# Retention state of a streaming-encoder layer: the block ahead of a core's own taken as a seventh tile of the x-by-keys product, its values projected for its last 32 tokens in four column quarters

## The chip, the cores and the metric

The kernel runs on the 8 cores of one Trainium2 chip, all with the same program. Each core owns 128 of the 1024 tokens and computes what it needs of earlier tokens itself; the cores exchange nothing. The metric is the device time in microseconds of the slowest core. Lower is better.

## The reference, cut to what matters

One layer: a joint input projection, a retention group (4 heads, keys of 64, values of 128) beside a sliding-window attention group, an output projection, LayerNorm, a gated ConvFFN, LayerNorm, and a gated embedding. The change touches the retention group:

```python
q = rotary(q, pos, inv_freq, RET_QK_DIM)
k = rotary(k, pos, inv_freq, RET_QK_DIM) * (RET_QK_DIM ** -0.5)
...
scores = jnp.einsum('bnihd,bnjhd->bnhij', qc, kc) * intra_decay
y_intra = jnp.einsum('bnhij,bnjhe->bnihe', scores, vc)
kv = jnp.einsum('bnjhd,bnjhe->nbhde', kc * key_decay[:, :, None], vc)
...
_, prev = lax.scan(step, jnp.zeros(kv.shape[1:], kv.dtype), kv)
y_cross = jnp.einsum('bnihd,nbhde->bnihe', qc * query_decay[:, :, None], prev)
```

Chunks are 64 tokens. Inside a chunk the scores run both ways; earlier chunks enter by the state `prev`, the decayed sum over all earlier tokens of key times value. A core needs that state at the start of its own 128 tokens. It also needs two tokens just before its own (the halo of a convolution of width 3 further on), and for these the values of the block ahead.

## The kernel before, in words

**Names.** A core has a window of 256 tokens: the block ahead (128 tokens) and its own block (128). `PRE_T` = 6 further blocks of 128 lie before the window. `rk`, `rv`, `rq`, `rg` are the retention projections; `akv`, `aq` those of attention. Weights and x arrive in units of 1 MB (`UNIT` = 2048 columns by 128 partitions, fp32) in 14 slots of SBUF; the table `SLOT` gives each unit its slot. SyncE issues all loads in the order of `UNITS`, and each waits for the last use of the unit that held its slot before (`last_use`, L308 to L319; the issue is `load`, L325 to L330). The order around the change is rv0, rv1, xT0 to xT2, x0 to x2, then out3, out0, out1, out2 (the output projection), then the units of the FFN, which go round a ring of slots, `TURNS`.

**State of the six blocks.** Their values are never made. The state is K'V = K'(X W) = (K'X) W, so TensorE first multiplies x by the decayed keys. The steps:
1. xT0 to xT2 are split into a high part (fp32r, ScalarE, `tall_split`) and a remainder (VectorE, `tall_lo`); three products (`three`, L371 to L373: high by high, high by low, low by high) make the keys of each block t (the loop from L490, `pre_proj`).
2. VectorE rotates and decays them out of PSUM (L1171 to L1176), ScalarE copies the high part (`k_hi`, L875 on) and VectorE makes the remainder (`pre_lo`).
3. x0 to x2 hold the same six blocks, tokens on partitions; ScalarE splits them (`flat_split`), VectorE makes the remainders (`flat_lo`). All remainders, before and after, are made on VectorE.
4. For each of 8 slices k of the model width, six blocks by three products add up in one bank (L546 to L562, `kx_done`), ScalarE copies it (`take_kx`).
5. The result times the weights rv gives the state (L588 to L597, `st_done`), as matmuls of 64 weight columns, written in turn to the lower and upper half of the partitions.

**The block ahead.** Its values are projected in full with those of the own block: L459 to L470 run b = 0 (block ahead, bank 3) and b = 1 (own, bank 4), each 2 pairs of heads by 8 matmuls of 256 columns, `tokens`, L384. The attention scores stand after the first eight. Its keys come from the window's `rk` projection, are turned by TensorE (L515), decayed to `k_prev` (L1186), and `k_prev` by the values (L566 to L571, `own_done`) is the block's own part of the state. ScalarE copies it (L891 to L896), and VectorE adds it to the decayed state of the six (L1220 to L1225, `state_decay`). The halo scores (L522) and their product with the values (L585) use all 128 tokens of the block.

**Order elsewhere.** TensorE: own part of the chain is rg0, rg1, rv with scores, then the transposes of the probabilities (L477 to L486), then the six key blocks, turned keys, scores, attention output, x by keys, the state, the output projection, the FFN from L652. ScalarE: split of xT0, exponentials (L853 to L855), splits of xT1 and xT2, value copies, splits of x0 to x2, the two Silu gates, `probsT`, `k_hi`. VectorE: row maxima, remainder of xT0, normalisation, remainders of xT1, xT2, x0, key blocks with remainder of x1, then remainder of x2, sums over the output weights (L1203), their centring (L1212 to L1215, `centred_d`). TensorE's first output product (L613) waits for `centred_d`.

Of the kernel before, what the change touches and what calls it, by code (L numbers as in the profile page):

```python
# [16 lines left out]
P = 128  # L17
# [3 lines left out]
NK = MODEL // P  # L21
# [15 lines left out]
PRE_T = TOKENS // P - 2  # L37
W = 512
# [13 lines left out]
B_SDEC = B_KDEC_PRE + PRE_T * RET_HEADS  # L52
B_IDENT = B_SDEC + PAIRS
# [12 lines left out]
PREVIOUS = ["xT0", "xT1", "xT2", "x0", "x1", "x2"]  # L66
# [4 lines left out]
         "x1", "x1_hi", "x2", "x2_hi", "kx", "out3", "out0", "out1", "out2"]  # L71
# [25 lines left out]
def build(nc, lead, xw, x_units, w_units, cst_a_in, cst_q_in, cst_b_in, small_in, pos_in, conv_in, ln2, pT_in, out):  # L97
# [3 lines left out]
    with ctx:  # L101
# [46 lines left out]
        flat_hi = {f"x{j}": parts[SLOT[f"x{j}_hi"]][:, :] for j in range(3)}  # L148

# [12 lines left out]
        av, rv = sb("av", [2, P]), sb("rv", [2, RET_HEADS * RET_V])  # L162
# [7 lines left out]


# [4 lines left out]
        k_prev = sb("k_prev", [RET_HEADS * RET_QK])  # L176
# [29 lines left out]
        k_decay_pre = cst_b[:, B_KDEC_PRE:B_SDEC].rearrange("p (t h) -> p t h", t=PRE_T)  # L206
        state_decay = cst_b[:, B_SDEC:B_IDENT]
# [28 lines left out]
        def unit(u, shape, buffer=slots):  # L236
# [19 lines left out]
        rk_hi_s, rk_lo_s, xT_lo_s, x_lo_s, x_hi_s = (  # L256
            sem(n) for n in ("rk_hi", "rk_lo", "xT_lo", "x_lo", "x_hi"))
# [5 lines left out]
        kx_done, kx_s, own_done, own_s, st_done, st_s = (  # L263
            sem(n) for n in ("kx_done", "kx", "own_done", "own", "st_done", "st"))
# [41 lines left out]
        FLAT_READ = [max(k for k in range(NK) for t in range(PRE_T) if flat_block(k, t)[0] == j) + 1 for j in range(3)]  # L306

        def last_use(u):  # L308
# [7 lines left out]
                    "x": (kx_done, FLAT_READ[j % 3]), "x0_hi": (kx_done, FLAT_READ[0]), "x1_hi": (kx_done, FLAT_READ[1]),  # L316
# [7 lines left out]
        def _(sp):  # L324
            def load(u):  # L325
                if before(u):

                    sp.wait_ge(*last_use(before(u)))
                src = x_units[PREVIOUS.index(u)] if u in PREVIOUS else w_units[SHARED.index(u)]
                sp.dma_start(slots[SLOT[u]][:, :], src).then_inc(unit_in[SLOT[u]], 16)  # L330
# [35 lines left out]
        def _(pe):  # L366
# [75 lines left out]
            def att_scores():  # L442
# [11 lines left out]
                mm(bank(0)[0:GROUP * HALO, 0:2 * P].rearrange("p (g k) -> p g k", g=KV_HEADS),  # L454
# [4 lines left out]
            for b in range(2):  # L459

                if b:
                    pe.wait_ge(rot_aq, 2)
                for p in range(PAIRS):
                    wait_unit(pe, f"rv{p}")
                    toks = slice(b * P, (b + 1) * P)
                    last = tokens(bank(3 + b)[:, p * 256:(p + 1) * 256], lambda k: xT[:, k, toks],
                                  lambda k: rv_w[p][:, k, :])
                    if b == 0 and p == 0:
                        att_scores()
                last.then_inc(proj_v, 1)  # L470
# [5 lines left out]
            pe.wait_ge(cst_b_s, 16)  # L476
            for e in range(2):  # L477
                pe.wait_ge(a_prob, e + 1)
                for b in range(4):
                    last = transpose(bank(1 + e)[:, b * P:(b + 1) * P], probs[:, e, b, :])  # L480
                last.then_inc(a_pT, 1)
            pe.wait_ge(a_prob, 3)
            pe.wait_ge(v_s, 2)
            for g in range(KV_HEADS):
                last = transpose(bank(3)[:, g * 8:(g + 1) * 8], probs_h[0:GROUP * HALO, g, :], GROUP * HALO)
            last.then_inc(a_pT, 1)  # L486

# [1061 lines left out]
```

## Time and profile before

| what | us |
|---|---|
| median of the runs (lowest 255.52) | 255.69 |
| the profiled execution, its own time | 254.16 |
| its span on the slowest core (core 2) | 252.6 |
| spans of the 8 cores | 250.5 to 252.6 |
| TensorE busy on core 2 | 245.2 |
| VectorE busy | 175.1 |
| ScalarE busy | 108.8 |

The times are those of the slowest core. The profile is of one execution; its span runs from the first to the last instruction, and 1.5 us of its time lie outside it. Times in the rows below are microseconds from the start of that span on core 2. An fp32 matmul shows as two instructions, an fp32r one as one, so an "x48" of fp32 is 24 matmuls. The busy time of one matmul includes its way through the array; what it costs in a row of them is the distance from start to start.

### The profile page before, as it was taken

To read this page: it belongs to the slowest core of one execution; us is meant where nothing else is said; L and a number is where in the kernel's file an instruction comes from. 1 tells how busy PE (TensorE), PEld (TensorE's weight loads), DVE (VectorE), ACT (ScalarE), POOL (GpSimd) and SP (SyncE) were. 2 spreads that over 40 slices of the span, in tenths; PEclk is the share of its full clock that TensorE was granted. 3 is DMA by queue.
4 is the path that set the end of the run, shared out by engine and by line. 5 is a ranking of instruction groups with operands and counts; after the bars stand their busy time and mean duration, and the time that the engine had idled before them with its cause. 6 is when DMAs were issued, how large, how long until landed. Compare 5 with 4: busy or idle time off the path is not lost.

```text
span 252.6 us, 5383 instructions; the slowest of 8 cores (250.5 to 252.6 us)
## 1 busy us (share of the span) xinstructions
PE 245.2 (97%) x1844; PEld 230.8 (91%) x1844; DVE 175.1 (69%) x372; ACT 108.8 (43%) x218; POOL 3.7 (1%) x15
## 2 busy tenths in 40 slices
PE   7789999999999999999999999999999999999994
PEld 7579999789999999999999999999999999998794
DVE  0089885688859977076788568877887787787722
ACT  0223320598712117812754464455446455641221
POOL 2000010000000000000000000000000000000000
PEclk9999999999999999999999999999999999999999
DMA  4899999992045999997278799999999998900002
GB/s 130 278 348 335 341 361 334 337 330 74 0 170 180 326 311 354 333 353 278 82 287 276 230 329 291 340 329 346 340 353 332 355 327 306 344 6 0 4 0 83
DMA packets 12074, 63.99 MB, mean 253 GB/s; under 512 B 1680, under 2 KB 3344, under 8 KB 4880
## 3 DMA queue, kind: packets, MB, share of 16 engines
q1 hardware_dynamic: 10512, 61.56, 71.5%
q10 hardware_dynamic: 1536, 2.10, 2.6%
q8 instruction: 15, 0.25, 0.4%
q14 instruction: 11, 0.09, 0.1%
HBM read 62.73 MB, written 0.52 MB: 250 GB/s over the span
## 4 chain that ended last, share of the span: by engine, by line
PE 91%; DMA 4%; SPq 2%; DVE 1%; issue 1%; ACT 0%; DVEq 0%; ACTq 0%
PE bank L672 31%; PE bank L378 7%; PE bank L606 6%; PE bank L384 6%; PE bank L371 5%; PE bank L373 5%; PE bank L372 5%; DMA slot<-lead 4%; PE bank L690 4%; PE bank L681 4%; PE bank L683 4%; PE bank L759 2%; PE bank L753 2%; PE bank L752 2%; PE bank L593 1%; SPq L333 1%
## 5 line engine op out<-in xcount | busy, mean ns | idle before, releaser
L672 PEld LDWEIGHTS bank<-hT,slot 128*128 128x128 f32 x672 | 78.4, 190 | 1.8
L672 PE MATMUL bank<-hT,slot 128*128 128x130 f32 x672 | 78.8, 275 | 0.0
L1330 DVE SCALAR_TENSOR_TENSOR conv_ab<-bank,conv,conv_ab 128x128 f32<-128x128 f32 x84 | 29.4, 349 | 16.2 <-ACT conv_ab L951 11.4
L994 DVE TENSOR_TENSOR down_lo<-slot,down_hi 128x1024 fp32r<-128x1024 f32 x22 | 26.8, 1216 | 0.1
L951 ACT ACTIVATE conv_ab<-bank,conv 128x128 f32<-128x128 f32 x42 | 19.1, 455 | 14.8 <-PE bank L672 14.7
L790 ACT ACTIVATE down_hi<-slot 128x1024 fp32r<-128x1024 f32 x22 | 23.0, 1046 | 1.2 <-DMA slot<-w_units 1.2
L790 ACT ACTIVATE part<-slot 128x512 fp32r<-128x512 f32 (+1 forms) x20 | 17.5, 877 | 9.9 <-DMA slot<-lead 9.1
L963 ACT ACTIVATE conv_ab<-conv_ab 128x128 f32<-128x128 f32 x22 | 6.8, 310 | 33.4 <-DVE conv_ab L1330 33.4
L994 DVE TENSOR_TENSOR part<-slot,part 128x512 fp32r<-128x512 f32 (+1 forms) x20 | 20.1, 1005 | 0.0
L681 PE MATMUL bank<-down_hi,g_hi 128*128 128x512 f32 x44 | 19.2, 436 | 0.0
L378 PE MATMUL bank<-slot,slot 128*128 128x130 f32 x160 | 18.0, 275 | 0.0
L378 PEld LDWEIGHTS bank<-slot,slot 128*128 128x128 f32 x160 | 17.9, 191 | 0.0
L683 PE MATMUL bank<-down_lo,g_hi 128*128 128x512 f32 x44 | 17.3, 393 | 0.0
L606 PE MATMUL bank<-mixT,slot 128*128 128x130 f32 x128 | 15.1, 276 | 0.0
L606 PEld LDWEIGHTS bank<-mixT,slot 128*128 128x128 f32 x128 | 14.7, 191 | 0.2 <-issue 0.2
L384 PE MATMUL bank<-slot,slot 128*128 128x256 f32 x64 | 14.3, 382 | 0.1
L384 PEld LDWEIGHTS bank<-slot,slot 128*128 128x128 f32 x64 | 12.0, 190 | 2.2 <-issue 0.7
L690 PE MATMUL bank<-down_hi,g_lo 128*128 128x512 f32 x44 | 14.0, 394 | 0.0
L373 PE MATMUL bank<-k_hi,part 128*128 128x256 f32 x48 | 13.6, 283 | 0.0
L372 PE MATMUL bank<-k_lo,part 128*128 128x256 f32 x48 | 13.5, 282 | 0.0
L371 PE MATMUL bank<-k_hi,part 128*128 128x256 f32 x48 | 13.5, 282 | 0.0
L373 PE MATMUL bank<-part,part 128*128 128x256 f32 x48 | 13.5, 281 | 0.0
(223 smaller groups left out, 401.0 us busy)
## 6 DMA issues: line engine op xcount, KB each, us to landing
slot<-w_units SPq DMA_DIRECT2D x48, 1024.0 KB, 9.9
slot<-x_units SPq DMA_DIRECT2D x6, 1024.0 KB, 31.2
slot<-lead SPq DMA_DIRECT2D x4, 256.0 KB, 10.5
gains<-ln SPq DMA_DIRECT2D x1, 1024.0 KB, 10.5
ple_w<-w_units SPq DMA_DIRECT2D x1, 1024.0 KB, 12.7
slot<-xw ACTq DMA_DIRECT2D x3, 256.0 KB, 9.5
slot<-lead ACTq DMA_DIRECT2D x2, 256.0 KB, 10.2
slot<-lead SPq DMA_DIRECT2D x3, 128.0 KB, 3.9
```

What stands on the lines that cost most here:

```text
L371: mm(dst, a_hi, b_hi, start=first, stop=False)
L372: mm(dst, a_hi, b_lo, start=False, stop=False)
L373: return mm(dst, a_lo, b_hi, start=False, stop=last)
L378: last = mm(dst, w(k), x(k), start=k == 0, stop=k == NK - 1)
L384: last = mm(dst, x(k), w(k), start=k == 0, stop=k == NK - 1)
L606: ins = mm(bank(OUT_BANK[n])[:, i * QW:(i + 1) * QW], w[:, k, (m % 2) * P:(m % 2 + 1) * P], mixT[:, k, :], start=first and k == heads[0] a ...
L672: last = mm(dst, w[:, part, k, :], x[:, k, :], start=k == 0, stop=k == NK - 1)
L681: mm(bank(D_BANK[half]), g_hi[:, f % 4, :], down_hi[:, f % 3, cols], start=False, stop=False, skip_group_check=True)
L683: mm(bank(D_BANK[half]), g_hi[:, f % 4, :], down_lo[:, f % 3, cols], start=False, stop=False, skip_group_check=True)
L790: return A(dst, src, ACT.Copy)
L994: return V.tensor_tensor(dst, src, hi.bitcast(fp32), ALU.subtract)
L1330: last = V.scalar_tensor_tensor(out=c, in0=u, scalar=par[:, 2 - back:3 - back], in1=c, op0=ALU.mult, op1=ALU.add)
```

## The change

The block ahead joins the six as a seventh tile of step 4: its `k_prev` is split into high part and remainder like the others, the decay of the six is counted from the end of the seventh, and the separate product, its copy and its addition are gone. x is loaded for seven blocks: x0 to x2 in full and x3 of half a unit, in slot 7. The values of the block ahead are made for its last 32 tokens only: slices k of the model width are dealt to four quarters of the weight columns, so that partitions 32j to 32j+31 of bank 3 hold the sum over k = j and j + 4; the halo scores are repeated in the four quarters, and the product over 128 partitions adds them up.

Slots and loads:

```diff
-        "rk_hi": 11, "xw": 12, "xT2": 13, "x0": 0, "x1": 1, "x2": 2, "x0_hi": 3, "x1_hi": 4, "x2_hi": 5, "kx": 6, "out3": 7,
-        "out0": 8, "out1": 11, "out2": 13}
-TURNS = [0, 3, 1, 4, 2, 5, 6, 9, 10, 8]
-GATE_HI = [12, 7, 13, 11]
+        "rk_hi": 11, "xw": 12, "xT2": 13, "x0": 0, "x1": 1, "x2": 2, "x0_hi": 3, "x1_hi": 4, "x2_hi": 5, "kx": 6, "x3": 7,
+        "out3": 13, "out0": 8, "out1": 11, "out2": 0}
+TURNS = [3, 1, 4, 2, 5, 7, 6, 9, 10, 8]
+GATE_HI = [12, 13, 11, 0]
...
-            j, at = divmod((k * PRE_T + t) * P, UNIT)
+            j, at = divmod((k * KX_T + t) * P, UNIT)
```

TensorE:

```diff
-                mm(bank(0)[0:GROUP * HALO, 0:2 * P].rearrange("p (g k) -> p g k", g=KV_HEADS),
+                pe.wait_ge(silu_s, 1)
+                mm(bank(5)[0:GROUP * HALO, 0:2 * P].rearrange("p (g k) -> p g k", g=KV_HEADS),
...
-            for b in range(2):
-
-                if b:
-                    pe.wait_ge(rot_aq, 2)
...
+            for p in range(PAIRS):
+                wait_unit(pe, f"rv{p}")
+                last = tokens(bank(4)[:, p * 256:(p + 1) * 256], lambda k: xT[:, k, P:WIN], lambda k: rv_w[p][:, k, :])
+                if p == 0:
+                    att_scores()
+            last.then_inc(proj_v, 1)
+
+
+            for k0 in range(0, NK, P // TAIL):
+                for p in range(PAIRS):
+                    for j in range(P // TAIL):
+                        last = mm(bank(3)[j * TAIL:(j + 1) * TAIL, p * 256:(p + 1) * 256], xT[:, k0 + j, P - TAIL:P],
+                                  rv_w[p][:, k0 + j, :], start=k0 == 0 and p == 0, stop=k0 > 0 and p == PAIRS - 1,
+                                  skip_group_check=True)
+            last.then_inc(proj_v, 1)
...
-                elif t == 1:
-                    pe.wait_ge(a_exp, 3)
-                else:
+                elif t > 1:
                     pe.wait_ge(pre_read, t - 1)
-                pe.wait_ge(xT_lo_s, t // 2 + 1)
+                pe.wait_ge(xT_lo_s[t // 2], 1)
...
+                if t == 1:
+                    turn_probs()
...
-                last = mm(bank(2)[:, p * 2 * HALO:(p + 1) * 2 * HALO], rkT[:, p, 0:P], rqT[:, p, :, 0:HALO],
-                          start=True, stop=True)
+                for j in range(P // TAIL):
+                    last = mm(bank(2)[j * TAIL:(j + 1) * TAIL, p * 2 * HALO:(p + 1) * 2 * HALO], rkT[:, p, P - TAIL:P],
+                              rqT[:, p, :, 0:HALO], start=True, stop=True)
...
-                for t in range(PRE_T):
+                for t in range(KX_T):
...
-                        pe.wait_ge(x_lo_s, j + 1)
+                        pe.wait_ge(x_lo_s[j], 1)
...
-            pe.wait_ge(kx_s, NK - 1)
-            pe.wait_ge(kprev_s, 1)
-            for p in range(PAIRS):
-                last = mm(bank(7)[:, p * 256:(p + 1) * 256], k_prev[:, p * P:(p + 1) * P],
-                          rv[:, 0, p * 256:(p + 1) * 256], start=True, stop=True)
-            last.then_inc(own_done, 1)
```

`turn_probs` holds the ten transposes of the probabilities, which stood ahead of the first key block.

ScalarE, in its new order: the two Silu gates right after the query copies; splits of xT0 and xT1; the exponentials; the two value copies; the split of xT2; then

```diff
             for t in range(PRE_T):
                 act.wait_ge(pre_rot, t + 1)
                 copy(k_hi[:, t, :], k_pre[:, t, :]).then_inc(k_hi_s, 1)
+                if t < 3:
+                    flat_split(t)
+                if t == 0:
+                    turned_probs()
+            act.wait_ge(kprev_s, 1)
+            copy(k_prev_hi[:, :], k_prev[:, :]).then_inc(k_hi_s, 1)
+            flat_split(3)
...
-            act.wait_ge(own_done, 1)
-            for s in range(2):
-                rows = slice(s * RET_QK, (s + 1) * RET_QK)
-                last = copy(state_o[rows, :, :],
...
```

VectorE:

```diff
             tall_lo(0)
+            tall_lo(1)
             for e in range(2):
                 att_normalise(e, probs[:, e, :, :], P, 4)
...
-            tall_lo(1)
-            tall_lo(2)
-            flat_lo(0)
...
-                if t == 0:
-                    flat_lo(1)
                 if t:
                     pre_lo(t - 1)
-            pre_lo(PRE_T - 1)
+                if t == 1:
+                    tall_lo(2)
+                if t == 3:
+                    flat_lo(0)
...
-            flat_lo(2)
+            pre_lo(PRE_T - 1)
+            dve.wait_ge(k_hi_s, KX_T)
+            dve.wait_ge(kprev_s, 1)
+            split_lo(k_prev_lo[:, :], k_prev[:, :], k_prev_hi[:, :]).then_inc(k_lo_s, 1)
+
+            for j in range(1, 4):
+                flat_lo(j)
...
-            dve.wait_ge(own_s, 1)
-            for p in range(PAIRS):
-                last = V.scalar_tensor_tensor(out=state_o[:, p, :], in0=kv_front[:, p, :],
...
+            V.tensor_copy(state_o[:, :, :], kv_front).then_inc(st_s, 1)
```

The constants follow: `to_state` counts from the end of the seventh block, `state_decay` is gone, and the halo's decay holds its last 32 rows four times.

## Rows read from the trace of the kernel before

**Rows 1.** The page: busy time of the engines, and TensorE's granted clock in 40 slices.

```profile
PE 245.2 (97%) x1844; PEld 230.8 (91%) x1844; DVE 175.1 (69%) x372; ACT 108.8 (43%) x218; POOL 3.7 (1%) x15
...
PEclk9999999999999999999999999999999999999999
```

**Rows 2.** The waits of TensorE, whole span, first and last: us, times, longest.

```profile
PE bank L397 <- POOL ones_rms L1413: 1.4, 1, 1.4
...
PE bank L473 <- DVE h L1387: 0.3, 1, 0.3
```

**Rows 3.** Timeline of TensorE, 22 to 59 us: start, busy us, line, out<-in, shapes, count.

```profile
22.86 18.03 PE L378 MATMUL bank<-slot,slot 128*128 128x130 f32 x160
40.97 3.69 PE L384 MATMUL bank<-slot,slot 128*128 128x256 f32 x16
...
46.88 10.63 PE L384 MATMUL bank<-slot,slot 128*128 128x256 f32 x48
57.34 1.04 PE L473 MATMUL bank<-cst_b,probs 128*128 128x128 f32 x8
...
58.53 0.39 PE L371 MATMUL bank<-part,x_hi 128*128 128x256 f32 x1
```

**Rows 4.** Timeline of TensorE, 75.7 to 78.4 us.

```profile
75.72 0.38 PE L473 MATMUL bank<-cst_b,rkT 128*128 128x128 f32 x2
...
76.80 0.50 PE L522 MATMUL bank<-rqT,rkT 128*128 128x4 f32 x4
77.23 0.65 PE L536 MATMUL bank<-probsT,v_even 128*64 128x256 f32 x4
...
78.15 0.24 PE L540 MATMUL bank<-probsT_h,av 128*64 128x8 f32 x4
78.31 0.39 PE L371 MATMUL bank<-k_hi,part 128*128 128x256 f32 x1
```

**Rows 5.** Timeline of TensorE, 95 to 102 us.

```profile
95.54 1.03 PE L569 MATMUL bank<-rv,k_prev 128*128 128x256 f32 x4
96.40 0.38 PE L583 MATMUL bank<-score,rv 128*128 128x128 f32 x2
...
98.17 3.71 PE L593 MATMUL bank<-slot,slot 128*64 128x128 f32 x64
101.82 2.95 PE L606 MATMUL bank<-mixT,slot 128*128 128x130 f32 x24
```

**Rows 6.** Timeline of ScalarE, 46 to 61 us; in brackets idle time before and what ended it.

```profile
46.80 1.91 ACT L790 ACTIVATE x_hi<-slot 128x2048 fp32r<-128x2048 f32 x1 [11.05 <-DMA slot<-x_units]
48.70 0.37 ACT L849 ACTIVATE probs<-bank,stat 128x128 f32<-128x128 f32 x1
...
52.46 1.89 ACT L790 ACTIVATE x_hi<-slot 128x2048 fp32r<-128x2048 f32 x1
...
59.30 1.92 ACT L790 ACTIVATE part<-slot 128x2048 fp32r<-128x2048 f32 x1 [0.86 <-DMA slot<-x_units]
```

**Rows 7.** Timeline of VectorE, 48 to 100 us.

```profile
48.81 2.29 DVE L994 TENSOR_TENSOR part<-slot,x_hi 128x2048 fp32r<-128x2048 f32 x1
...
53.83 0.41 DVE L1130 TENSOR_TENSOR probs_h<-probs_h,stat 8x256 f32<-8x256 f32 x1
...
76.05 0.42 DVE L1171 TENSOR_TENSOR by_cos<-bank,k_tables 128x256 f32<-128x256 f32 x1 [1.08 <-PE bank L373]
...
79.37 2.28 DVE L994 TENSOR_TENSOR part<-slot,part 128x2048 fp32r<-128x2048 f32 x1
...
90.45 2.29 DVE L1201 TENSOR_REDUCE w_sums<-slot 128x8 f32<-128x2048 f32 x1 [1.71 <-DMA slot<-w_units]
...
95.50 4.49 DVE L1214 TENSOR_TENSOR slot<-slot,w_sum 128x2048 f32<-128x2048 f32 x2
```

**Rows 8.** Timeline of SyncE's DMA issues: those of out0 and out2.

```profile
75.95 0.33 SPq L330 DMA_DIRECT2D slot<-w_units  x1
...
76.85 0.38 SPq L330 DMA_DIRECT2D slot<-w_units  x1
```

More of the change, by code:

```diff
@@ L37 @@
 PRE_T = TOKENS // P - 2
+KX_T = PRE_T + 1
+TAIL = 32
 W = 512
@@ L65 @@
 SLOTS = 14
-PREVIOUS = ["xT0", "xT1", "xT2", "x0", "x1", "x2"]
+PREVIOUS = ["xT0", "xT1", "xT2", "x0", "x1", "x2", "x3"]
 OTHERS = ["xw", "rk_hi", "x0_hi", "x1_hi", "x2_hi", "kx"]
@@ L70 @@
 UNITS = ["rk", "xw", "rk_hi", "akv", "rq", "aq0", "aq1", "rg0", "rg1", "rv0", "rv1", "xT0", "xT1", "xT2", "x0", "x0_hi",
-         "x1", "x1_hi", "x2", "x2_hi", "kx", "out3", "out0", "out1", "out2"]
+         "x1", "x1_hi", "x2", "x2_hi", "x3", "kx", "out3", "out0", "out1", "out2"]
 LEAD = ["rk", "akv"]
@@ L148, in build @@
         flat_hi = {f"x{j}": parts[SLOT[f"x{j}_hi"]][:, :] for j in range(3)}
+        flat_hi["x3"] = parts[SLOT["x3"]][:, UNIT // 2:UNIT]
         N_TRIG = 2 * WIN + PRE_T * HALF_R
@@ L262, in build @@
             sem("a_" + n) for n in ("score", "max", "rest", "exp", "prob", "pT", "pT_s", "y", "mix"))
-        kx_done, kx_s, own_done, own_s, st_done, st_s = (
-            sem(n) for n in ("kx_done", "kx", "own_done", "own", "st_done", "st"))
+        kx_done, kx_s, st_done, st_s = (
+            sem(n) for n in ("kx_done", "kx", "st_done", "st"))
         r_y, r_sq, r_ms, r_rstd, r_mix = (sem("r_" + n) for n in ("y", "sq", "ms", "rstd", "mix"))
@@ L486, in _, with turn_probs @@
-            last.then_inc(a_pT, 1)
+            def turn_probs():
+                pe.wait_ge(cst_b_s, 16)
+                for e in range(2):
+                    pe.wait_ge(a_prob, e + 1)
+                    for b in range(4):
+                        last = transpose(bank(1 + e)[:, b * P:(b + 1) * P], probs[:, e, b, :])
+                    last.then_inc(a_pT, 1)
+                pe.wait_ge(a_prob, 3)
+                pe.wait_ge(v_s, 3)
+                for g in range(KV_HEADS):
+                    last = transpose(bank(3)[:, g * 8:(g + 1) * 8], probs_h[0:GROUP * HALO, g, :], GROUP * HALO)
+                last.then_inc(a_pT, 1)
@@ L832, in _ @@
                     swap(rq_sw, rq_raw[:, :, :].rearrange("p n t -> p (n t)"), swap_rq)
+            for j in range(2):
+                act.wait_ge(proj_rg, j + 1)
+                A(gate_r[:, 2 * j:2 * j + 2, :].rearrange("p n t -> p (n t)"), bank(5 + j)[:, 0:2 * QW], ACT.Silu)\
+                    .then_inc(silu_s, 1)
             A(newton[:, 0:1], ones_rms[:, 0:1], ACT.Exp)
@@ L837, in tall_split @@
                 split_hi(tall_hi[f"xT{j}"], f"xT{j}").then_inc(x_hi_s, 1)
-            tall_split(0)
+            for j in range(2):
+                tall_split(j)
             def flat_split(j):
-                act.wait_ge(*last_use(before(f"x{j}_hi")))
-                split_hi(flat_hi[f"x{j}"], f"x{j}").then_inc(x_hi_s, 1)
+                if j < 3:
+                    act.wait_ge(*last_use(before(f"x{j}_hi")))
+                wait_unit(act, f"x{j}")
+                src = slots[SLOT[f"x{j}"]][:, :] if j < 3 else slots[SLOT[f"x{j}"]][:, 0:UNIT // 2]
+                copy(flat_hi[f"x{j}"], src).then_inc(x_hi_s, 1)
             def exps(n, src, dst, rows, blocks):
@@ L889, in _ @@
                 take_kx(k)
-            act.wait_ge(own_done, 1)
-            for s in range(2):
-                rows = slice(s * RET_QK, (s + 1) * RET_QK)
-                last = copy(state_o[rows, :, :],
-                            bank(7).rearrange("p (n s e) -> p n s e", n=PAIRS, s=2)[rows, :, s, :])
-            last.then_inc(own_s, 1)
             act.wait_ge(l_weights, 1)
@@ L1142, in _ @@
             dve.wait_ge(a_score, 3)
-            row_max(2, bank(0)[:, 0:256], GROUP * HALO, KV_HEADS)
+            row_max(2, bank(5)[:, 0:256], GROUP * HALO, KV_HEADS)
             settle()
```

103 lines of the change are left out of this document (41 added, 62 removed).

## The prediction

> **What bounds the kernel now.** I read the shares of busy time first: TensorE is busy for 245.2 of 252.6 us, VectorE for 175.1, and TensorE's clock is granted in full in every slice [rows 1], so there is no clock to win or lose. Next come TensorE's waits. There are four groups of them, from 1.4 us for the first fill to 0.3 for a transpose near the end [rows 2]; the two between are the first x and the first weights. None lies in the stretch that the change rewrites. From the first retention values (40.97 us [rows 3]) to the output projection (101.82 [rows 5]) TensorE never stands still, so the kernel gets shorter by what TensorE sheds there, less any wait that the new order brings. The timelines of TensorE price the parts [rows 3 to 5]; those of ScalarE, VectorE and SyncE [rows 6 to 8] tell how late the other engines may be.
>
> **What TensorE sheds and takes on.** All prices are distances from start to start.
>
> *Values of the block ahead.* 48 instructions of 256 columns run from 46.88 to 57.34 [rows 3]: 0.218 us each. The block ahead had 16 matmuls, 32 instructions: -6.97 us.
>
> *Own part of the state.* Four instructions from 95.54 to 96.40 [rows 5]: -0.86 us. ScalarE's copy and VectorE's addition behind it leave too; both were covered by TensorE's next work, so they give nothing.
>
> *Seventh tile.* 144 fp32r instructions run from 78.31 [rows 4] to 95.54 [rows 5]: 17.23 / 144 = 0.120 us. Eight slices by three products are 24 more: +2.87 us.
>
> *The 32-token values.* 16 matmuls again, 32 instructions of 256 columns, but on 32 weight columns each, the quarters taken in turn. No row has quarters. Halves there are: the state's 64 instructions of 128 columns on 64 weight columns, halves in turn, take 98.17 to 101.82, 0.057 us each [rows 5], while full-width instructions of 130 columns take 18.03 / 160 = 0.113 [rows 3]. Two halves run at once, at no visible loss. The bounds are: four quarters at once, 32 x 0.218 / 4 = 1.74 us; two at once, as the halves, 3.49; none at once, 6.97. Less than 1.74 isn't possible: each quarter still has eight of these instructions to run one after another. I take 1.74, because the nearest row scales with the number of parts exactly: +1.74 us.
>
> The Trainium skill, "TensorE: Matmul & The Clock Gate", Part 3 (packing small matmuls), speaks against a full factor: three 32-column tiles gave 2.38 there, not 3. Carried to four tiles, an estimate from that page, this is 4 x 2.38 / 3 = 3.2, so 2.2 us in place of 1.74 and a sum 0.45 us worse. The halves of this trace show no such loss, so the sum stays by the rows.
>
> *Halo scores.* Two matmuls become eight, in quarters. Four instructions took 0.43 us from 76.80 to 77.23 [rows 4], the turn to half-width columns at 77.23 included. The tiny half-width ones of the attention halo took (78.31 - 78.15) / 4 = 0.04 us each [rows 4]; 16 of these are 0.64. Between nothing more (four at once) and +1.3 (16 at the old 0.108, less 0.43) I take +0.3.
>
> *Changes of column mode.* I read 0.1 us for one: 0.43 against about 0.3 for four tiny instructions. Three more come (into the 32-token values, out of them, into the halo scores): +0.3, between 0 and 0.5.
>
> Sum: -6.97 - 0.86 + 2.87 + 1.74 + 0.3 + 0.3 = **-2.6 us**.
>
> **Whether the others keep up.** Times are those of the trace, moved by the sums above.
>
> *Attention halo scores.* They now use bank 5 and wait for the first Silu. Its projection ends with the queries' and gates' run, before 40.97 us [rows 3], and ScalarE then has 11 us of idle time before xT0 [rows 6]. Covered; the table load for Silu lies there too.
>
> *First key block.* TensorE reaches it at 57.34 - 6.97 + 1.74 + 0.2 = 52.3 us, the transposes now standing behind block 1. xT0's remainder ends at 48.81 + 2.29 = 51.1 [rows 7], since xT0 lands just before 46.80 [rows 6], which the change doesn't touch. 1.2 us spare.
>
> *Probabilities.* The exponentials now queue behind ScalarE's split of xT1, which waits for its landing. xT0 lands before 46.80 and x1, four units on, at 59.30 [rows 6]: one in 3.1 us, so xT1 at 49.9, split by 51.8. The exponentials take 52.46 - 48.70 = 3.76 us [rows 6]: 55.6. VectorE makes xT1's remainder to 54.1 and normalises in 54.24 - 51.10 = 3.1 us [rows 7], done at 57.3. TensorE wants them after two key blocks (24 x 0.119 each, 58.53 to 75.72 being six [rows 3, 4]) at 58.1. 0.8 us spare, the tightest place. Late probabilities would cost their lateness alone, and the blocks after it, whose remainders are then ready, would not add to it.
>
> *Key blocks.* A block comes every 2.87 us, of which VectorE stood idle for 1.08 before the last [rows 7], so its own work for one is 1.8 us. It starts 2.1 us late (57.3 for a block that ends at 55.2). Behind blocks 1 and 3 it now makes the remainders of xT2 and x0, 2.2 us each. In turn: blocks 0 and 1 done by 60.9, xT2 by 63.1, block 2 (ends at 62.1) by 64.9, block 3 (65.0) by 66.8, x0 by 69.0, block 4 (67.9) by 70.8, level with block 5, which ends at 70.7. TensorE needs a block's bank only two blocks on and xT2 at 65.0, so it doesn't wait.
>
> *Seventh tile.* Before, VectorE was through its key and score work 3.65 us after the last block (75.72 to 79.37 [rows 4, 7]). One more remainder, of 256 columns where 2048 take 2.28 [rows 7], I take as 0.4: the seventh tile's is there at 74.8. TensorE starts x by keys at 78.31 - 4.6 = 73.7 and wants the seventh after 18 instructions, at 75.9. 1.1 us spare. The remainders of x1, x2 and x3 then take 2.2, 2.2 and 1.1 us; TensorE wants them at 79.5, 85.2 and 91.0, and gets them at 77.0, 79.2 and 80.3. x3 is issued after key block 3, at about 65 us, when x2, one unit behind x1 (59.30 [rows 6]), has landed.
>
> *Output weights.* out2 moves from the slot of xT2 to that of x0, so SyncE issues it only when slice 2 of x by keys is done: 73.7 + 63 x 0.120 + 0.2 = 81.5 us, where it was 76.85 [rows 8]. The FFN's units queue behind it and have 30 us to spare. From out2's landing (90.45 [rows 7]) to the end of the centring (95.50 + 4.49) VectorE took 9.5 us. TensorE now wants the centring at 101.82 - 2.6 = 99.2, so out2 must land by 89.7. The three output units took 90.45 - 75.95 = 14.5 us from the first issue to the last landing [rows 7, 8]. out0 and out1 are now issued at about 71, five us earlier, so that even three units issued there would land by 85.6, and out2 one unit (3 to 4 us) after whichever is later, its issue or that. I expect 86 to 89.
>
> Nothing is left over for TensorE to wait for. After the state, all follows TensorE as before, 2.6 us earlier.
>
> The profiled execution would go from 254.16 to 251.6 us. The median of the runs shown is 255.69, 1.5 above it, and I carry the difference: 255.69 - 2.6 = **253.1 us**, 1.0% less. A measurement of this kernel can tell about 2% (5.1 us) from no change, so this counts as within.
>
> **The rivals.**
> 1. *Quarters pair up.* If only two column quarters run at a time, the 32-token values take 3.49 us: 253.1 + 1.75 = 254.9. For it: two at once is all that the trace shows. Against it: the halves show no loss that would hint at a limit.
> 2. *Quarters run one by one, slower than before.* The values then cost 6.97, as in full, and the seventh tile comes on top: -2.6 + 5.2 = +2.6, 258.3 us. It turns the change into a loss from 4.3 us on for the values, 0.135 us an instruction. Against it: the halves.
> 3. *out2 comes late.* If it needed as long from its issue as before (90.45 - 76.85 = 13.6 us), it would land at 95.1, 5.4 us after the point above, and the kernel would stand at 258.5; from 92.3 on the gain is gone. For it: 9.5 us of VectorE work hang on this landing. Against it: those 13.6 us held two other units, which are now ahead by five us.
> 4. *VectorE runs late* in the probabilities or the last remainders, by 1 to 2 us beyond the spare time: 254 to 255. For it: it carries two more remainders, and the spare time is 0.8 to 1.2 us in three places.
> 5. *The block's values were hidden anyway*, so that nothing changes: 255.7. Against it: TensorE had no wait there at all [rows 2].
>
> **How the numbers follow.** The forecast with its small terms (252.1 to 254.0) gets 0.57, rival 1 0.14, rival 2 0.06, rival 3 0.06, rival 4 0.13, rival 5 0.04. At the lower end stands the sum with the mode changes and halo scores at nothing (-3.2) and a median at the profiled execution's own level, 1.5 us lower (254.16 - 3.2): 251.0. At the upper end rivals 1, 4 and 5 are held, and rivals 2 and 3 in part: 257.0. Faster by over 2% (below 250.6) is in no case, and only an unseen gain gives it: 0.04. Slower by over 2% (above 260.8) needs rivals 2 and 3 together or a wait that I don't see: 0.05. The rest, 0.91, is within.
>
> **What would show it.** In the profile after: the 32-token values at about 0.055 us an instruction (0.11: rival 1; 0.22: rival 2); x by keys with 168 instructions in 20.1 us; no wait of TensorE from 40 to 105 us beyond 0.3 us; out2 landing before 89.7; TensorE's first product of the output projection 2.6 us earlier after the first values than the 60.8 us of before [rows 3, 5]. The prediction is wrong if a wait of a microsecond or more stands ahead of the turned probabilities, the first slice of x by keys, or the output projection, or if that distance has shrunk by 2.6 us and the time has not.

## The result, and the profile after

The changed kernel takes 252.73 us (median of 4 runs, 252.0 to 254.36) where the one before took 255.52 on the same chip (median of 3 runs, 254.8 to 255.69). Runs in a slower state of the chip (here one of the kernel before, 277.71 us) are left out of every median and ratio from here on. The ratio is 0.9876, with a 95% interval from 0.9836 to 0.9915: 1.2% less by the ratio, 2.8 us or 1.1% by the medians, where 2.6 us or 1.0% was forecast. The profiled execution took 252.0 us, its slowest core (core 2) 250.5, the other cores 248.1 to 250.3. All rows of after are of core 2 unless another core is named.

The page: busy time of the engines and TensorE's clock. TensorE is busy for 2.7 us less than in [rows 1], with 32 more instructions, and the clock is still granted at nine tenths or more in every slice but the last (0.997 over the span of this core).

```profile
PE 242.5 (97%) x1876; PEld 227.3 (91%) x1876; DVE 175.7 (70%) x373; ACT 106.0 (42%) x216; POOL 3.9 (2%) x15
...
PEclk9999999999999999999999999999999999999998
```

The waits of TensorE: us in all, times, longest. Against [rows 2] two are new: 1.6 us in the FFN (L689, the products with the last `down` weights) and 0.2 us in front of the first `up` products (L680). None stands between the first retention values and the output projection.

```profile
PE bank L689 <- DVE g_hi L1355: 1.6, 1, 1.6
PE bank L407 <- POOL ones_rms L1422: 1.4, 1, 1.4
PE bank L426 <- DMA slot<-lead: 1.0, 2, 0.6
PE bank L487 <- DVE h L1396: 0.3, 1, 0.3
PE bank L421 <- DMA slot<-xw: 0.3, 1, 0.3
PE bank L680 <- ACT hT L941: 0.2, 1, 0.2
```

The timeline of TensorE over the rewritten stretch (start, busy us, line, out<-in, shapes, count), which answers to [rows 3 to 5]:

```profile
39.70 3.62 PE L394 MATMUL bank<-slot,slot 128*128 128x256 f32 x16
43.15 1.92 PE L460 MATMUL bank<-akT,aqT 128*128 128x128 f32 x12
...
45.53 3.72 PE L394 MATMUL bank<-slot,slot 128*128 128x256 f32 x16
49.18 1.93 PE L481 MATMUL bank<-slot,slot 128*32 128x256 f32 x32
51.04 0.38 PE L381 MATMUL bank<-part,x_hi 128*128 128x256 f32 x1
...
56.80 1.04 PE L487 MATMUL bank<-cst_b,probs 128*128 128x128 f32 x8
...
69.64 1.03 PE L532 MATMUL bank<-rqT,rkT 128*128 128x256 f32 x4
70.59 0.31 PE L537 MATMUL bank<-rqT,rkT 128*32 128x4 f32 x16
70.94 0.65 PE L551 MATMUL bank<-probsT,v_even 128*64 128x256 f32 x4
...
72.02 0.39 PE L381 MATMUL bank<-k_hi,part 128*128 128x256 f32 x1
...
74.28 0.28 PE L381 MATMUL bank<-k_prev_hi,part 128*128 128x256 f32 x1
...
92.09 0.38 PE L591 MATMUL bank<-score,rv 128*128 128x128 f32 x2
...
97.50 2.95 PE L614 MATMUL bank<-mixT,slot 128*128 128x130 f32 x24
```

What the reader is to see: the 32 quarter instructions (128\*32) take 51.04 - 49.18 = 1.86 us from start to start; the 16 halo scores in quarters take 70.94 - 70.59 = 0.35; x by keys takes 92.09 - 72.02 = 20.07 us. From the first values to the output projection it is now 97.50 - 39.70 = 57.80 us, where it was 101.82 - 40.97 = 60.85 [rows 3, 5]: 3.05 us less. Over the eight cores it was 60.76 to 60.85 before and is 57.77 to 58.30 after, the upper end being core 1, which waits 0.4 us for the centring at L614.

The rest of this core's span differs between the two executions too. It reaches the first values 1.27 us earlier (39.70 against 40.97), since it waits less in the first fill. Behind the start of the output projection it takes 153.0 us where it took 150.8, with the two new waits of 1.6 and 0.2 us among them. Neither is in the rewritten stretch.

The timeline of VectorE, which answers to [rows 7]; in brackets the idle time before and what ended it:

```profile
47.25 2.27 DVE L1004 TENSOR_TENSOR part<-slot,x_hi 128x2048 fp32r<-128x2048 f32 x1
...
55.34 0.41 DVE L1142 TENSOR_TENSOR probs_h<-probs_h,stat 8x256 f32<-8x256 f32 x1
...
72.76 0.42 DVE L1004 TENSOR_TENSOR k_prev_lo<-k_prev,k_prev_hi 128x256 fp32r<-128x256 f32 x1
...
84.20 2.29 DVE L1215 TENSOR_REDUCE w_sums<-slot 128x8 f32<-128x2048 f32 x1 [1.10 <-DMA slot<-w_units]
87.58 2.29 DVE L1215 TENSOR_REDUCE w_sums<-slot 128x8 f32<-128x2048 f32 x1 [1.09 <-DMA slot<-w_units]
89.78 2.03 DVE L1219 TENSOR_REDUCE x_sum<-slot 128x130 f32<-128x1040 f32 x1
...
92.65 4.49 DVE L1228 TENSOR_TENSOR slot<-slot,w_sum 128x2048 f32<-128x2048 f32 x2
```

Four deadlines are read by laying these beside TensorE's rows. xT0's remainder is done at 49.52, wanted at 51.04. The probabilities are done at 55.75, wanted at 56.80. The seventh tile's remainder is done at 73.18, wanted at 74.28. The centring, which hangs on out2's landing just before 87.58, is done at 97.14, wanted at 97.50: 0.36 us of spare time, the least of the four.

### The profile page after: what moved, and what is told of

It is laid out like the page before. It is cut to its first block, busy times and chain, and to the rows that moved or that the text cites. A ratio compares the mean times of both kernels' runs of the same rounds, so it can differ in the third digit from the quotient of the medians.

```text
span 250.5 us, 5448 instructions; the slowest of 8 cores (248.1 to 250.5 us)
## 1 busy us (share of the span) xinstructions
PE 242.5 (97%) x1876; PEld 227.3 (91%) x1876; DVE 175.7 (70%) x373; ACT 106.0 (42%) x216; POOL 3.9 (2%) x15
## 4 chain that ended last, share of the span: by engine, by line
PE 72%; DMA 14%; DVE 6%; issue 3%; SPq 1%; ACT 1%; DVEq 0%; ACTq 0%
PE bank L680 19%; DMA slot<-w_units 10%; PE bank L388 7%; PE bank L614 6%; PE bank L381 5%; PE bank L382 5%; PE bank L383 5%; DMA slot<-lead 4%; PE bank L394 3%; PE bank L689 2%; PE bank L698 2%; PE bank L691 2%; PE bank L767 2%; PE bank L760 2%; PE bank L761 2%
## 5 line engine op out<-in xcount | busy, mean ns | idle before, releaser
L680 PEld LDWEIGHTS bank<-hT,slot 128*128 128x128 f32 x672 | 78.5, 190 | 2.2 <-issue 0.4
L680 PE MATMUL bank<-hT,slot 128*128 128x130 f32 x672 | 78.8, 275 | 0.2 <-ACT hT L941 0.2
L798 ACT ACTIVATE part<-slot 128x512 fp32r<-128x512 f32 (+2 forms) x21 | 18.6, 884 | 8.5 <-DMA slot<-lead 8.5
L1004 DVE TENSOR_TENSOR part<-slot,part 128x512 fp32r<-128x512 f32 (+2 forms) x21 | 21.1, 1015 | 0.0
L689 PE MATMUL bank<-down_hi,g_hi 128*128 128x512 f32 x44 | 19.1, 435 | 1.6 <-DVE g_hi L1355 1.6
L388 PEld LDWEIGHTS bank<-slot,slot 128*128 128x128 f32 x160 | 17.9, 191 | 0.0
L614 PE MATMUL bank<-mixT,slot 128*128 128x130 f32 x128 | 15.1, 276 | 0.0
L614 PEld LDWEIGHTS bank<-mixT,slot 128*128 128x128 f32 x128 | 14.7, 191 | 0.2 <-issue 0.2
L689 PEld LDWEIGHTS bank<-down_hi,g_hi 128*128 128x128 f32 x44 | 8.3, 188 | 2.9 <-issue 2.0
L1215 DVE TENSOR_REDUCE w_sums<-slot 128x8 f32<-128x2048 f32 x4 | 9.0, 2282 | 2.2 <-DMA slot<-w_units 2.2
```

Source lines behind the costliest of these rows:

```text
L388: last = mm(dst, w(k), x(k), start=k == 0, stop=k == NK - 1)
L614: ins = mm(bank(OUT_BANK[n])[:, i * QW:(i + 1) * QW], w[:, k, (m % 2) * P:(m % 2 + 1) * P], mixT[:, k, :], start=first and k == heads[0] a ...
L680: last = mm(dst, w[:, part, k, :], x[:, k, :], start=k == 0, stop=k == NK - 1)
L689: mm(bank(D_BANK[half]), g_hi[:, f % 4, :], down_hi[:, f % 3, cols], start=False, stop=False, skip_group_check=True)
L798: return A(dst, src, ACT.Copy)
L1004: return V.tensor_tensor(dst, src, hi.bitcast(fp32), ALU.subtract)
```

## The experiments

Two theories on the whole stood at the start. Theory A: TensorE is the only bound, so what it sheds shows in full. Theory B: the weights that follow eat part of it, in the FFN's weight stream (the 1.6 us at L689). For the quarters the theories are that four run at once (packing) or that they pair up or don't overlap. Each ratio is against runs of the kernel before that were measured beside it. "Distance" is the time from the start of the first values to that of the output projection, over the eight cores.

**The changed kernel again.** No edit.

> The changed kernel once more, beside the next three. Theory A (TensorE's sum): it sheds 3.05 us between the first retention values and the output projection (60.85 to 57.80 us in the two traces), nothing waits for that, and the time falls by 3 us, a ratio of 0.988. Theory B (the FFN's weight stream): TensorE waits up to 1.6 us for the last down weights, because it is now ahead of the transfers; then a part of the 3 us is lost again and the ratio lies at 0.990 to 0.995, with that wait on several cores.

Measured 251.05 us beside 254.14, ratio 0.9883 (0.9870 to 0.9896): -3.1 us by the medians and -3.0 by the ratio. The distance is 57.77 to 58.00 on the eight cores. From the start of the output projection to the end of the span it is 151.0 us on the mean of the cores before and 151.1 here (151.5 in the first execution after). The FFN wait is on core 5 alone (0.6 us). Theory A: the trace's 3.05 us show in full. Theory B takes nothing off this median.

**Halves, and full width, for the values.** One size is changed: the block ahead has its values for its final 64 tokens in two column halves, or for all its 128 tokens at full width.

```diff
-TAIL = 32
+TAIL = 64
```

> The values of the block ahead for 64 tokens in two column halves: 32 instructions as before, two at once. Packing theory: 0.109 us each, 3.5 us for the values where the quarters took 1.86, the distance from the first values to the output projection 59.5 us (57.8 with quarters), the time 1.7 us longer than e1_same. Rival (a narrow instruction is cheaper by itself, whatever runs beside it): 64 columns cost between 0.058 and 0.218, not exactly half. Theory B: less than 1.7 us shows in the time.

```diff
-TAIL = 32
+TAIL = 128
```

> The values of the block ahead for all 128 tokens, full columns, so only the seventh tile is left of the change: 32 instructions of 0.218 us, 6.97 us. Theory A: the distance to the output projection is 62.7 us, the time 4.9 us longer than e1_same and 1.9 longer than the kernel before (257.5). Theory B: since transfers gain on TensorE in these 5 us, the wait at the end goes and less than 4.9 us shows, 3 to 4.

The timeline of TensorE, with 64 tokens (core 1):

```profile
49.82 3.67 PE L481 MATMUL bank<-slot,slot 128*64 128x256 f32 x32
53.42 0.38 PE L381 MATMUL bank<-part,x_hi 128*128 128x256 f32 x1
```

and with 128 (core 1):

```profile
46.55 3.72 PE L394 MATMUL bank<-slot,slot 128*128 128x256 f32 x16
50.10 7.07 PE L481 MATMUL bank<-slot,slot 128*128 128x256 f32 x32
56.82 0.47 PE L381 MATMUL bank<-part,x_hi 128*128 128x256 f32 x1
```

The same 32 instructions of 256 columns take 6.72, 3.60 and 1.86 us at full width, in halves and in quarters. The distance follows: 57.8 us in quarters, 59.4 in halves, 62.6 to 62.8 at full width (63.5 on one core, which waits for the centring). The times follow: 252.94 us in halves (ratio 0.9953, 0.9936 to 0.9970), 256.08 at full width (1.0093, 1.0072 to 1.0113), where 251.05 stood in quarters: 1.9 and 5.0 us more. Without the quarters the seventh tile is a loss of 1.9 us by the medians and 2.4 by the ratio; rival 2, which is this case, had priced it at 2.6.

**Quarters in a row.** The quarters are no longer taken in turn: all eight instructions of one quarter stand together.

```diff
-            for k0 in range(0, NK, P // TAIL):
-                for p in range(PAIRS):
-                    for j in range(P // TAIL):
+            for j in range(P // TAIL):
+                for k0 in range(0, NK, P // TAIL):
+                    for p in range(PAIRS):
```

> The same sixteen 32-column matmuls, but all of one quarter in a row before the next quarter. Packing theory: instructions on one quarter can't overlap, so each costs 0.216 us, 6.9 us for the values, time 5 us longer than e1_same (about 257.6). Rival (32 weight columns are cheap by themselves): 0.058 us each, distance and time as e1_same.

Measured 253.91 us, ratio 0.9993 (0.9977 to 1.0008), 2.9 us above the changed kernel: neither no overlap (5 us more) nor full overlap (none). So 32 weight columns aren't cheap by themselves: the same instructions take 1.86 or 4.53 us by their order alone. The timeline of TensorE (core 0):

```profile
50.41 4.59 PE L481 MATMUL bank<-slot,slot 128*32 128x256 f32 x32
54.94 0.39 PE L381 MATMUL bank<-part,x_hi 128*128 128x256 f32 x1
```

and the same instructions by stretches (stretch, its length, busy time, in brackets the instructions that touch it; granted clock, DMA share and GB/s):

```profile
50.41:51.30 0.89, 0.89 (x5) 1.00 0.99 331
51.30:52.19 0.89, 0.89 (x9) 1.00 0.95 341
52.19:53.08 0.89, 0.89 (x10) 1.00 1.09 368
53.08:53.97 0.89, 0.89 (x10) 1.00 0.90 249
53.97:54.95 0.98, 0.98 (x6) 1.00 1.14 318
```

In the first stretch about one instruction runs per 0.21 us, one quarter alone; in the middle twice as many; at the end one quarter alone again. If a quarter starts when four of the eight before it have gone, that is 4 alone, 24 in pairs and 4 alone: (4 + 12 + 4) x 0.21 = 4.2 us, and 4.53 were measured. So instructions behind one another on one quarter hold back those of the next for about half of the run. That the number is four is read from these counts; nothing else tried it.

**The probabilities first.** The transposes of the probabilities go ahead of the first key block again; ScalarE takes the exponentials before the split of xT1, VectorE the normalisation before its remainder.

```diff
+            turn_probs()
             PRE_BANK = (7, 0)
...
-                if t == 1:
-                    turn_probs()
...
-            for j in range(2):
-                tall_split(j)
+            tall_split(0)
...
+            tall_split(1)
             tall_split(2)
...
-            tall_lo(1)
             for e in range(2):
                 att_normalise(e, probs[:, e, :, :], P, 4)
             att_normalise(2, probs_h[0:GROUP * HALO, :, :], GROUP * HALO, KV_HEADS)
+            tall_lo(1)
```

> The changed kernel with the old order around the probabilities: transposes ahead of the first key block, exponentials ahead of the split of xT1, normalisation ahead of xT1's remainder. Theory (the order is what lets TensorE's savings through): TensorE reaches the transposes at 51.0 us, after the 32-token values; the last normalisation would be done about 52.6, so TensorE waits some 1.6 us there for the probabilities and the time is 1.6 us above e1_same, ratio 0.994. Rival (the order does not matter, since xT1 or the key blocks would hold TensorE up anyway): ratio as e1_same, 0.988.

Measured 252.04 us beside 253.92, ratio 0.9915 (0.9892 to 0.9938): 0.8 us more than the changed kernel by the ratios, about half of what was expected. The distance grew to 58.68 to 59.84. The timeline of TensorE (core 4) shows the two waits, 0.28 and 0.31 us, between the three groups of transposes:

```profile
50.97 0.66 PE L487 MATMUL bank<-cst_b,probs 128*128 128x128 f32 x4
51.90 0.63 PE L487 MATMUL bank<-cst_b,probs 128*128 128x128 f32 x4 [0.28 <-DVE probs L1141]
52.84 0.26 PE L487 MATMUL bank<-cst_b,probs_h 8*128 8x8 f32 x2 [0.31 <-DVE probs_h L1141]
```

So the new order is a needed part of the change, not a tidying: once TensorE comes five microseconds earlier, VectorE is late in the old place. The run puts all three engines' orders back at once; what each is worth by itself it doesn't tell.

**Six tiles.** x by keys leaves out the seventh tile's 24 products, so the state lacks the block ahead; all else stays. This measures the other side of the exchange: TensorE's 2.84 us.

```diff
-                    last = three(bank(PRE_BANK[k % 2])[:, 0:256], hi, lo, k_hi_of(t), k_lo_of(t), t == 0,
-                                 t == KX_T - 1)
+                    if t < PRE_T:
+                        last = three(bank(PRE_BANK[k % 2])[:, 0:256], hi, lo, k_hi_of(t), k_lo_of(t), t == 0,
+                                     t == PRE_T - 1)
```

> The changed kernel without the 24 products of the seventh tile (the block ahead is left out of the state; loads, splits and remainders stay). Theory A (what TensorE sheds in this stretch shows in full): 2.85 us less than e1_same, ratio 0.977. Theory B (the output weights or the FFN's weight stream set the next limit): x by keys then ends 2.85 us earlier and slice 2 only 1.1 us earlier, so out2, issued behind it, lands about a microsecond earlier, the centring ends at 96 us and TensorE wants it at 94.6: a wait of 1 to 2 us ahead of the output projection on most cores, ratio 0.981 to 0.985.

Measured 251.05 us, ratio 0.9883 (0.9849 to 0.9916, that is 0.8 us either way): no gain over the changed kernel is seen, though TensorE has 2.85 us less to do. The distance is 55.27 to 57.06 over the cores, and a wait of 0.2 to 2.0 us stands before the output projection on every core. The waits of TensorE on core 6, where it is longest:

```profile
PE bank L615 <- DVE slot L1229: 2.0, 1, 2.0
```

and the timeline of VectorE there:

```profile
84.16 2.29 DVE L1216 TENSOR_REDUCE w_sums<-slot 128x8 f32<-128x2048 f32 x1 [1.37 <-DMA slot<-w_units]
86.85 2.29 DVE L1216 TENSOR_REDUCE w_sums<-slot 128x8 f32<-128x2048 f32 x1 [0.40 <-DMA slot<-w_units]
89.05 1.95 DVE L1220 TENSOR_REDUCE x_sum<-slot 128x130 f32<-128x1040 f32 x1
...
91.82 4.49 DVE L1229 TENSOR_TENSOR slot<-slot,w_sum 128x2048 f32<-128x2048 f32 x2
```

VectorE stands idle for 1.37 and 0.40 us, waiting for out1 and out2, and only then makes the sum over x, which needs neither. This is the place of rival 3, now the next limit.

**The gains behind the weights.** The last layer norm's gains (1 MB) are loaded behind the FFN's last weights instead of in their midst, to see whether they cause the FFN wait.

```diff
-                if u == f"up{NF // 2}":
-
-                    sp.wait_ge(o_done, 3)
-                    sp.dma_start(gains[:, :, :], ln2).then_inc(gains_s, 16)
                 load(u)
+            sp.wait_ge(o_done, 3)
+            sp.dma_start(gains[:, :, :], ln2).then_inc(gains_s, 16)
```

> The changed kernel with the 1 MB of the second LayerNorm's gains loaded behind the last FFN weights in place of ahead of unit up11. Theory B (the last down weights come late because the stream runs at its limit): every FFN unit from up11 on lands some 3 us earlier, ScalarE's waits for the down weights (3 to 7 us in the profile after) shrink below 2, and the wait of up to 1.6 us at the last down product is gone on every core; the time falls by 0 to 0.8 us below e1_same. Theory A: no change of the median beyond 0.3 us, since in e1_same only one core waited (0.6 us).

Measured 251.09 us, ratio 0.9876 (0.9849 to 0.9903): not told apart from the changed kernel. ScalarE still waits for the `down` weights (three times, 2.6 us at most, on core 0), and TensorE still 0.3 us in the FFN there. So the gains aren't needed for this wait.

**out2 earlier.** x3 goes to slot 0 behind slice 2 of x by keys and out2 takes the slot of xT2, as before the change; VectorE makes x3's remainder behind the row sums of out3, out0 and out1. The FFN's ring of slots is adapted to this (`TURNS`, `GATE_HI`).

```diff
-         "x1", "x1_hi", "x2", "x2_hi", "x3", "kx", "out3", "out0", "out1", "out2"]
+         "x1", "x1_hi", "x2", "x2_hi", "kx", "out3", "out0", "out1", "out2", "x3"]
...
-        "out3": 13, "out0": 8, "out1": 11, "out2": 0}
+        "out3": 7, "out0": 8, "out1": 11, "out2": 13}
...
-            flat_split(3)
...
+                if k == 4:
+                    flat_split(3)
...
-            for j in (3, 0, 1, 2):
+            for j in (3, 0, 1):
                 row_sums(j)
+            flat_lo(3)
+            row_sums(2)
```

> x3 takes slot 0 behind slice 2 of x by keys, and out2 the slot of xT2 as before the change, issued with out0 and out1. Out2 then lands about 83 to 85 us in place of 86.5 to 87.5, the centring is done 2 us earlier, and the 0.2 to 0.4 us that some cores waited ahead of the output projection go. If nothing else waits, the time is as e1_same or 0.2 us less; if x3, now landing about 85 to 86, is late for slice 6 (wanted at about 90 us), TensorE waits there instead and the time is longer.

Measured 252.05 us, ratio 0.9917 (0.9894 to 0.9939): 0.9 us worse than the changed kernel. The timeline of VectorE (core 5):

```profile
88.73 1.23 DVE L1005 TENSOR_TENSOR part<-slot,part 128x1024 fp32r<-128x1024 f32 x1 [4.63 <-ACT part L798]
89.88 2.28 DVE L1216 TENSOR_REDUCE w_sums<-slot 128x8 f32<-128x2048 f32 x1
...
94.89 4.49 DVE L1231 TENSOR_TENSOR slot<-slot,w_sum 128x2048 f32<-128x2048 f32 x2
```

x3, now last in the queue, comes late; VectorE stands 4.63 us before its remainder, and the rest of the centring stands behind it. TensorE waits 0.8 us for x3's remainder and 1.0 for the centring on that core. An earlier landing of one unit was paid with a later one of another. The order of the change is the better of the two.

**The sum over x moved ahead, with six tiles and with seven.** Theory C, formed from the six tiles: VectorE's chain behind out2 took their gain. The sum over x (2.03 us), which needs no output weights, moves into the time in which VectorE waits for out1. The first kernel has the edit of the six tiles too (the same products left out), the second is the changed kernel with this move alone.

```diff
             for j in (3, 0, 1, 2):
+                if j == 1:
+                    own(V.reduce_sum(x_sum[:, :], xT[:, :, Q0:WIN].rearrange("p k t -> p t k"), AX.X))
                 row_sums(j)
-            own(V.reduce_sum(x_sum[:, :], xT[:, :, Q0:WIN].rearrange("p k t -> p t k"), AX.X))
```

> e6_six_tiles with the sum over x (2.0 us on VectorE, needing no output weights) moved ahead of the sum over out1, into the time in which VectorE waits for out1 and out2. Theory C (in e6 the seventh tile's 2.85 us were swallowed by the chain from out2's landing to the centring, 9.5 us of VectorE): the chain gets 2 us shorter, the wait ahead of the output projection falls from 0.2 to 2.05 us to 0 to 0.3, the distance to it is 55.0 to 55.4 us on all cores, and the ratio 0.978 to 0.981. Rival (e6's time hung on something behind the output projection, or on the spread of the cores' first values): ratio stays at 0.988.

> The changed kernel, complete, with the same move of the sum over x. Theory C: the spare time of the centring grows from 0.4 us by about 2, the waits of up to 0.4 us ahead of the output projection go, distance 57.8 us on all cores; the time falls by 0.0 to 0.2 us, ratio 0.987 to 0.988, which can't be told from e1_same.

Six tiles: 248.66 us beside 254.25, ratio 0.9781 (0.9739 to 0.9822), with a distance of 55.19 to 55.40. That is 2.6 us below six tiles without the move by the ratios, and 5.6 below the kernel before. TensorE still waits 0.2 to 0.4 us for the centring on every core. The timeline of VectorE (core 1) has no idle time before out1 and out2 any more:

```profile
83.43 2.03 DVE L1220 TENSOR_REDUCE x_sum<-slot 128x130 f32<-128x1040 f32 x1
85.38 4.62 DVE L1216 TENSOR_REDUCE w_sums<-slot 128x8 f32<-128x2048 f32 x2
...
90.83 4.50 DVE L1230 TENSOR_TENSOR slot<-slot,w_sum 128x2048 f32<-128x2048 f32 x2
```

Theory C holds: with the chain shortened, the distance is 2.4 to 2.6 us less than the 57.8 of the changed kernel on every core. In size it is shown roughly only. The move ended most of the waits of 0.2 to 2.0 us, which is 1.0 us of distance on the mean of the cores; the 2.6 us are a difference of two ratios that are each known to about 1 us. Seven tiles with the move: 251.43 us, ratio 0.9878 (0.9839 to 0.9918), not told apart from the changed kernel's 0.9883. No core waits for the centring there, where one core did in each of two executions of the changed kernel; but that wait was 0.4 us at most, below what a time can show. No kernel here that computes the whole was measurably faster than the changed one.

## Why the prediction was right, point by point

*The bound.* Right: the stretch holds no wait of TensorE, so the time falls by what TensorE sheds there. Forecast -2.6, in the trace -3.05, by the ratio of the second measurement -3.0.

*Values of the block ahead, own part.* Right: with all 128 tokens the values take 6.72 us (6.97 in the prediction, from rows in another order of the slices). The own part's four instructions are gone.

*Seventh tile.* Right: 168 instructions in 20.07 us, 17.23 before: +2.84 where +2.87 was forecast.

*32-token values.* Right in kind, near in size: 1.86 us where 1.74 was taken. The 16 full-width instructions ahead of them take 49.18 - 45.53 = 3.65, where those ahead of the scores take 43.15 - 39.70 = 3.45; of the 0.2 between, half is the entry into quarters. The run at full width tells: there the same 16, with no change of column mode behind them, take 50.10 - 46.55 = 3.55. What the other half is, no run tells. Full width against quarters is 6.72 / 1.86 = 3.6, and 3.4 with 0.1 for that entry. By the Trainium skill, "TensorE: Matmul & The Clock Gate", Part 3, three tiles gave 2.38, which I had carried to 3.2 and 2.2 us as an estimate from that page. The trace doesn't agree with that estimate for four tiles: the run itself takes 1.86 us, closer to a full factor, and stays below 2.2 even with the entry (1.96). No run here has three.

*Halo scores and changes of mode.* One of the two terms was mis-sized. The three changes cost about the 0.3 us that stood for them: 0.1 into the values (3.65 against 3.55), 0.12 out of them if the run itself takes the 1.74 (1.86 - 1.74), and 0.08 into the halo scores. This last one lies in the four score products ahead of them, which take 70.59 - 69.64 = 0.95 us after and 76.80 - 75.93 = 0.87 before. The row of before, not shown in [rows 4]:

```profile
75.93 1.03 PE L518 MATMUL bank<-rqT,rkT 128*128 128x256 f32 x4
```

The halo scores themselves were priced at +0.3 and are shorter than before: 0.35 against 0.43 us [rows 4], with the change to half-width columns behind them in both. The step that failed is to take the 0.04 us of the "tiny half-width ones" for each of the 16: in quarters they take 0.35 / 16 = 0.02.

The measured terms: the values behind the attention scores took 57.34 - 46.88 = 10.46 us [rows 3] and take 51.04 - 45.53 = 5.51, which is -4.95 (the prediction's -6.97 + 1.74 and 0.2 for two changes of mode give -5.03). The halo scores with their entry are 0.87 + 0.43 before and 0.95 + 0.35 after: nothing. The sum is -4.95 - 0.86 + 2.84 = -2.97. On the other cores the distance was 60.76 or 60.77 us before and is 57.77 at the least after: -3.0. On core 2, 0.08 more come from the first 16 instructions of the values, which took 3.53 us in the one execution before and 3.45 after.

*Attention halo scores.* Right that they are covered: TensorE doesn't wait for them. But the table load that was expected for Silu isn't there. ScalarE runs the two gates at 36.4 and 40.0 us without one, where the kernel before spent 1.28 us on a load ahead of them (L868).

*The spare times.* Right within 0.3 us: 1.5 for the first key block (1.2 forecast), 1.05 for the probabilities (0.8 forecast; the prediction's own terms, 52.3 + 5.7 - 57.3, give 0.7), 1.1 for the seventh tile (1.1). out2 landed at 87.58, which is 88.85 on the clock of before (39.70 stands for 40.97): inside 86 to 89 and 0.85 before the 89.7 forecast as the limit. But that limit moved as TensorE came 0.45 us earlier than forecast, so the spare time was 0.36, not 0.85.

*The number.* That 253.1 us comes so near 252.73 is in part luck. The forecast started from 255.69, and the level moves from one measurement to the next: in the second one the two kernels stand at 254.14 and 251.05. What can be compared is the difference, and it was forecast 0.4 us too small.

*Nothing is left over to wait.* Not quite. Core 1 waits 0.4 us for the centring, which the prediction had bounded by 0.3. The 0.2 us at L680 are new on every core. They come from ScalarE: between two dependent activations of the layer norm, 0.37 us of idle time appear that the same code didn't have before. The timeline of ScalarE after (start, busy us, what; idle before in brackets):

```profile
116.06 0.37 ACT L921 ACTIVATE rstd<-bank,eps_ln 128x130 f32<-128x130 f32 x1 [0.95 <-PE bank L656]
116.81 0.31 ACT L924 ACTIVATE rstd<-rstd 128x130 f32<-128x130 f32 x1 [0.37 <-ACT rstd L921]
```

and before:

```profile
120.38 0.37 ACT L911 ACTIVATE rstd<-bank,eps_ln 128x130 f32<-128x130 f32 x1 [0.95 <-PE bank L648]
120.84 0.31 ACT L914 ACTIVATE rstd<-rstd 128x130 f32<-128x130 f32 x1
```

Their starts stood 0.46 us apart and now stand 0.75. That holds for all eight cores, in the profile of the kernel before and in all eleven of the changed kernel and its variants (0.73 to 0.75), so it belongs to the program and not to one execution. No run tells why. The wait in the FFN (1.6 us on core 2 after) hangs on the `down` weights' arrival: ScalarE waits 7.2 us in all for them in that execution, 1.2 in the one before. It changes from one execution to the next (0.6 us on one core in the second measurement), and three cores of the kernel before had 0.2 to 0.6 us of it. It is there without the gains in its way too; what causes it stays open. That a kernel that comes three microseconds earlier meets this more often is not shown: added up over the eight cores, ScalarE waits 24 us for these weights before, 39 in the first execution after and 23 in the second.

*The rivals.* 1 (quarters pair up) and 2 (one by one) fell: 3.60 and 6.72 us belong to halves and full width. In a row they take 4.53 us, between the two (3.49 and 6.97), about the 4.3 from which rival 2 saw the gain gone; the measured ratio there is 0.9993. That the order decides, the prediction didn't foresee. 3 (out2 late) fell in size, but its place is the next limit, as the six tiles showed. 4 (VectorE late) fell: the spare times held in the new order; with the old one the lateness is worth 0.8 us. 5 (hidden anyway) fell.

## What to carry to other kernels

- Few weight columns cost TensorE nearly as little as their share, if the column parts are dealt in turn: 6.72, 3.60 and 1.86 us for one, two and four parts; in a row, four parts gave 4.53.
- Price from start to start, in a stretch in which the bounding engine doesn't wait, and then list every deadline with its spare time: here the least spare (0.36 us) named the next limit, and the next 2.85 us shed gained nothing that could be measured until that chain was shortened.
- When an engine stands idle for a landing, give it work that doesn't need the landing: a sum of 2.03 us moved there brought out 2.6 us (known to about 1.3) in the kernel with six tiles, where TensorE waited for that chain, and nothing in the changed kernel, where it hardly did.

## What the runs showed of the hardware that wasn't expected

- Instructions in a row on one column quarter hold back the next quarter in part only: 4.53 us, between 1.86 and 6.72.
- Sixteen instructions of 4 columns in quarters take 0.35 us, less than four at full width with 0.43 [rows 4], both with the change to half-width columns behind them.
- A change from full width into column parts shows as 0.1 us on the instructions ahead of it: 3.65 against 3.55 us for 16 of 256 columns, 0.95 against 0.87 for four.
- Two dependent activations of ScalarE, whose code didn't change, start 0.75 us apart instead of 0.46 in the changed program, in each of its eleven profiles. The cause wasn't found.
